# Four stores at the end, K/V loads earlier in the stream, and buffer slots that retire during w_down

## The chip, the cores and the metric

The kernel runs on the 8 cores of one Trainium2 chip, the same program on each, and every core computes 64 of the 512 latent tokens. The metric is the device time in microseconds of the slowest core; shown times are medians over runs.

## The reference

One layer of a diffusion transformer for 512 latent tokens of width 2048 with 256 context tokens, all in float32:

```
mod = silu(c) @ w_ada + b_ada            # six vectors of 2048; the same for c_ctx
h  = rms_norm(x) * (1 + sc1) + sh1       # the context likewise
p  = h @ w_in                            # K/V columns, A and B queries, conv columns
y  = concat(global attention A, windowed attention B, gated short conv) @ w_out
x  = x + gt1 * rms_norm(y)
h2 = rms_norm(x) * (1 + sc2) + sh2
x  = x + gt2 * rms_norm((silu(h2 @ w_gate) * (h2 @ w_up)) @ w_down)
```

w_ada is 2048 x 12288, w_in 2048 x 5120, w_out 2048 x 2048, w_gate and w_up 2048 x 5632, w_down 5632 x 2048. Each core reads all the weights, some 297 MB, as K and V of every token are computed on each core and only the rest is cut by tokens.

## The kernel before

**Units and loads.** The weights stream through SBUF once. A unit is one load of weights and the PE work on it. Units 0 to 15 are wide loads of two adaLN blocks (2 MB each) into five wide buffers; then come, as `("w", u)`, four K/V units for heads of group B (U_KV = 16 on), four for group A (U_A = 20 on), 16 query units (U_Q = 24 on), 16 conv units (U_C = 40), 16 of w_out (U_O = 56), 96 of w_gate and w_up (U_G = 72), and w_down (U_D = 168): 42 full units and four of half the size, so that the two output banks can end one after the other. The other four adaLN blocks come as 64 items `("a", n)` of 1 MB, which DVE multiplies and adds up in `ada_steps` (L743 to L762), one instruction of 128x2048 per item, first step of a block at L759, others at L761.

**The order of the stream.** SP issues all of these loads, in the order of `stream()` (L70 to L79): `ADA_BEFORE[u]` (L66, L67) says how many adaLN items go ahead of unit u. Items are counted here from unit 0, which is item 0.

**Slots.** From unit 16 on each load goes to one of 19 slots of 8 KB per partition. `SLOT_LIVES` (L87 to L90) gives each slot its life: the unit from which it is free, the unit at which its life ends, and what must be over before its first load (for instance the wide buffer under it was used, or the x tiles, or the K/V work). `rings()` (L134 to L152) is the planner: for each item it takes, of the slots alive at that place, the one whose last content it expects to be used first, by `expected()` (L115 to L131) and the table `UNIT_TAKES` (L98), and it notes that content as the one to wait for. SP waits for exactly that before it issues the load (L424 to L446): `unit_used` counts PE's finished units, `ada_used` DVE's finished steps. So a reuse distance of 16 means that a load is issued once the item 16 places before it has been used. In w_gate, w_up and w_down all of 16 slots are alive, up to the end.

**PE.** `kv_unit` (L1036 to L1050) does the K/V units; behind the second and third of group A `ada_columns` (L1052 to L1059) sums two finished adaLN blocks into columns and raises `ada_sum`. DVE adds the bias to them at L817 (`mod2`) and raises `mod_add`, for which PE waits at L1101 ahead of the query units, whose output uses the same PSUM bank. In DVE's own order the add stands behind `ada_steps(ADA_AT_KEYS)`, 56 steps (L815), and the K normalisation and rotary work of group A follows. `halves` (L991 to L998) does the query, w_out, gate, up and w_down units.

**The end.** After the last w_down unit ACT squares the two banks (L681), PE adds up the sums, DVE forms the reciprocal root and writes the result into x1 (L978), raising `o_made` once per half of the columns. x1 is [128, 1024]: partitions 0 to 63 hold the first 1024 columns of the 64 tokens, partitions 64 to 127 the last 1024. SP stores it with two DMAs (L471 to L475):

```
for n in range(2):
    sp.wait_ge(o_made, n + 1)
    c = BANK * n
    sp.dma_start(out.rearrange("t (h n) -> h t n", h=2)[:, :, c:c + BANK], x1[:, c:c + BANK]).then_inc(stored, 16)
sp.wait_ge(stored, 32)
```

Of the kernel before, what the change touches and what calls it, by code (L numbers as in the profile page):

```python
# [31 lines left out]
BANK = 512  # L32
HALF = D // 2


U_KV = KC
U_A = U_KV + 4
U_Q = U_A + 4
U_C = U_Q + KC
U_O = U_C + KC  # L40
U_ATT = U_C + 8
U_G = U_O + KC

GROUPS = ((0, 2048), (2048, 2048), (4096, 1536))
U_D = U_G + 2 * KC * len(GROUPS)

U_LAST = U_D + FFN // P - 2
U_END = U_LAST + 4
# [14 lines left out]

ADA_BLOCKS = (3, 4, 2, 5)
ADA_END = len(ADA_BLOCKS) * KC
ADA_BEFORE = {U_KV + 1: 6, U_KV + 2: 6, U_KV + 3: 5, U_A: 6, U_A + 1: 7, U_A + 2: 8, U_A + 3: 8, U_Q: 8}  # L66
ADA_BEFORE.update({U_Q + n: 2 for n in (1, 2, 3, 4, 5)})  # L67


def stream():  # L70

    order, n = [], 0
    for u in range(U_END):
        for _ in range(ADA_BEFORE.get(u, 0)):
            order.append(("a", n))
# [8 lines left out]

WIDE = 5
WIDE_LAST = [max(u for u in range(U_KV) if u % WIDE == n) for n in range(WIDE)]
SLOT_LIVES = ([(s, U_KV, U_END, WIDE_LAST[s // 2]) for s in range(8)] +  # L87
              [(s, U_KV + 1, U_A + 2, "x_used") for s in (14, 16, 17, 18, 19)] +
              [(s, U_Q + 2, U_END, "kv_used") for s in (11, 12, 13)] + [(9, U_Q + 3, U_END, "ada_first_used")] +
              [(s, U_O + 6, U_END, "attended") for s in (14, 15)] + [(s, U_G + 2, U_END, "gate_used") for s in (8, 10)])  # L90

ADA_AT_KEYS = 56


# [37 lines left out]
def rings():  # L134

    slot, fill, before, fills = {}, {}, {}, {}
    used = expected()
    place = {item: n for n, item in enumerate(STREAM)}
    place["w", U_END] = len(STREAM)
    gates = {"x_used": used["w", KC - 2], "kv_used": used["w", U_Q - 1], "ada_first_used": used["w", U_A + 2],  # L140
             "attended": used["w", U_ATT + 7], "gate_used": used["w", U_O + 2]}
    lives = [[s, place["w", first] - 1, place["w", end], ("life", gate),
              gates[gate] if gate in gates else used["w", gate]] for s, first, end, gate in SLOT_LIVES]
    for n, item in enumerate(STREAM):
        if item[0] == "w" and item[1] < U_KV:
            continue
        life = min((v for v in lives if v[1] < n < v[2]), key=lambda v: v[4])
        s, _free, _, last, _when = life
        fills[s] = fills.get(s, 0) + 1
        slot[item], fill[item], before[item] = s, fills[s], last  # L150
        life[1], life[3], life[4] = n, item, used[item]
    return slot, fill, before  # L152


SLOT, FILL, BEFORE = rings()
X_ADA = sum(n for u, n in ADA_BEFORE.items() if u <= U_A + 2)

# [30 lines left out]
def hybrid_block(nc, a, out):  # L188
# [5 lines left out]
    def sem(name):  # L194
        return ctx.enter_context(nc.semaphore(name))

    with ctx:
# [47 lines left out]
        x1 = sb("x1", [P, HALF], R_X + 12288)  # L245
# [137 lines left out]
        o_made = sem("o_made")  # L383
        dchain = sem("dchain")
        stored = sem("stored")
# [6 lines left out]
        def half_rows(h):  # L392
            return slice(OWN * h, OWN * h + OWN)
# [20 lines left out]
        @block.sync  # L414
        def _(sp):
            for u in range(U_KV):
                n = u % WIDE
                if u >= WIDE:
                    sp.wait_ge(unit_used, u - WIDE + 1)
                if u < TT:  # L420
                    src = a["x"][P * u:P * u + P, :] if u < 4 else a["ctx"][P * (u - 4):P * (u - 4) + P, :]
                    sp.dma_start(xtok[:, u, :], src).then_inc(x_in[u], 16)
                sp.dma_start(wide[n][:], v_ada[:, u, 0:2 * D]).then_inc(wide_in[n], 16)
            for item in STREAM[U_KV:]:  # L424
                kind, u = item
                s = SLOT[item]
                before, n = BEFORE[item]
                if before == "a":
                    sp.wait_ge(ada_used, n + 1)
                elif before == "w":  # L430
                    sp.wait_ge(unit_used, n + 1)
                elif isinstance(n, int):
                    sp.wait_ge(unit_used, n + 1)
                elif n == "x_used":
                    sp.wait_ge(x_turned, 4 * TT)
                elif n == "kv_used":
                    sp.wait_ge(unit_used, U_Q)
                    sp.wait_ge(own_done, 1)
                elif n == "ada_first_used":
                    sp.wait_ge(ada_sum, 2)  # L440
                elif n == "attended":
                    sp.wait_ge(o_done, len(TILES))
                elif n == "gate_used":
                    sp.wait_ge(g_row, 2)
                to = stage[s]
                load = lambda dst, src: sp.dma_start(dst, src).then_inc(stage_in[s], 16)  # L446
                if kind == "a":
                    b, k = divmod(u, KC)
                    n = D * ADA_BLOCKS[b]
                    load(to[:, :], v_ada[:, k, n:n + D])  # L450
                elif u < U_Q:
                    b, q = divmod(u - U_KV, 4)
                    n = BANK * (1 - b)
                    load(to[:, :].rearrange("p (k n) -> p k n", k=4), v_in[:, 4 * q:4 * q + 4, n:n + BANK])
                elif u < U_O:
                    b, k = divmod(u - U_Q, KC)
                    n = 2 * BANK + QC * b
                    load(to[:, 0:QC], v_in[:, k, n:n + QC])
                elif u < U_G:
                    load(to[:, :], v_out[:, u - U_O, :])  # L460
                elif u < U_D:
                    g, k = divmod(u - U_G, KC)
                    n, width = GROUPS[g // 2]
                    load(to[:, 0:width], (v_gate, v_up)[g % 2][:, k, n:n + width])
                elif u < U_LAST:
                    load(to[:, :], v_down[:, u - U_D, :])
                else:
                    b, k = divmod(u - U_LAST, 2)
                    src = v_down[:, U_LAST - U_D + k, :].rearrange("p (h b n) -> p h b n", h=2, b=2)[:, :, b, :]
                    load(to[:, 0:HALF].rearrange("p (h n) -> p h n", h=2), src)  # L470
            for n in range(2):  # L471
                sp.wait_ge(o_made, n + 1)
                c = BANK * n
                sp.dma_start(out.rearrange("t (h n) -> h t n", h=2)[:, :, c:c + BANK], x1[:, c:c + BANK]).then_inc(stored, 16)
            sp.wait_ge(stored, 32)  # L475


        @block.gpsimd
# [35 lines left out]
        def _(act):  # L514
# [3 lines left out]
            def sqrt_(use, dst, src):  # L518
                act.wait_ge(rms, RSQRT_STEPS * use + 1)
                nc.scalar.activation(dst, src, ACT.Sqrt).then_inc(rms, 1)  # L520
# [144 lines left out]
            for h in range(2):  # L665
                c = slice(HALF * h, HALF * h + HALF)
# [28 lines left out]
            for g, (first, width) in enumerate(GROUPS):  # L695
                n = width // 4
# [11 lines left out]
            load_table(0, ACT.Sqrt)  # L708
            squares(2, lambda b: PS[:, F_BANK + b, :], fjunk, f_sq, last=True)
            sqrt_(USE_F, tss[:, 2, 3:4], tss[:, 2, 2:3])  # L710


        @block.vector
        def _(dve):
# [28 lines left out]
            def ada_steps(count):  # L743
                for _ in range(count):
                    n = taken[0]
                    taken[0] += 1
                    b, k = divmod(n, KC)
                    s = (acc, acc_first, acc_gate, acc)[b]
                    w = stage[SLOT["a", n]]
                    dve.wait_ge(stage_in[SLOT["a", n]], 16 * FILL["a", n])  # L750
                    if n:
                        dve.wait_ge(ada_used, n)
                    if k == 0:

                        if b in (0, 2):
                            dve.wait_ge(unit_used, U_KV)
                        if b == 3:
                            dve.wait_ge(ada_sum, 1)
                        nc.vector.tensor_scalar(s[:], w[:], sil[:, k:k + 1], None, ALU.mult).then_inc(ada_used, 1)  # L759
                    else:  # L760
                        nc.vector.scalar_tensor_tensor(s[:], w[:], sil[:, k:k + 1], s[:], ALU.mult, ALU.add)\  # L761
                            .then_inc(ada_used, 1)  # L762
# [48 lines left out]
            for t in range(3, TT):  # L811
                keep_x(t)
            keep_rows()
            first_mods()
            ada_steps(ADA_AT_KEYS)  # L815
            dve.wait_ge(ada_sum, 2)
            nc.vector.tensor_tensor(mod2[:].rearrange("p b k -> p (b k)"), PS[:, COLS_BANK, 0:2 * KC], colA[:, 3 * KC:5 * KC],  # L817
                                    ALU.add).then_inc(mod_add, 1)
            dve.wait_ge(table_in, 16 * N_TABLE)
            dve.wait_ge(ksq, 1)  # L820
            link(nc.vector.tensor_reduce(kss[:, 0, :], ks1[:].rearrange("p t h n -> p (t h) n"), AX.X, ALU.add))
# [129 lines left out]
            for n in range(2):  # L951
                c = slice(4 * n, 4 * n + 4)
# [5 lines left out]
            for g, (first, width) in enumerate(GROUPS):  # L958
                n = width // 4
# [368 lines left out]
```

## Time and profile before

| | before |
|---|---|
| median of 3 runs | 918.5 us (918.1 to 918.74) |
| profiled execution, its own time | 924.94 us |
| its span (slowest core, first to last instruction) | 922.9 us |
| spans of the 8 cores | 909.3 to 922.9 us |
| PE busy | 634.3 us (69%) |
| DVE busy | 213.9 us (23%) |
| ACT busy | 98.8 us (11%) |
| DMA moved | 298.30 MB, mean 323 GB/s |
| chain that ended last, by engine | DMA 78%, PE 13%, DVE 4% |

Times in the rows are microseconds from the first instruction of the core. The profile is of core 0 where nothing else is said. The DMA share of a stretch is the mean busy share of the core's 16 DMA engines, so one engine alone is 0.0625; shares a little over 1 are an effect of how pieces are counted into short stretches. PEclk is the granted TensorE clock as a share of full speed. In a timeline the brackets give the idle time before an instruction and what ended it.

### The profile page before, as it was taken

The page shows a single profiled execution, that of the slowest core. Times are in us where ns is not written, and L with a number is a line of the kernel's source. Part 1 is how long each engine was busy: PE and PEld are TensorE (multiplying, and loading weights), DVE is VectorE, ACT ScalarE, POOL GpSimd, SP SyncE. Part 2 cuts the span into 40 slices and gives each one's busy share as a digit, 9 for nine tenths or more (in the row PEclk, how much of TensorE's full clock was granted, in tenths as well). Part 3 has the DMA queues.
Part 4 walks back from the last instruction along what each step waited for, and adds up shares of the span by engine and source line. Part 5 has one row for each costly group of instructions (what it writes and reads, how often), then busy time and mean ns, then how long its engine had stood idle before and what let it go on. Part 6 is the DMA issues. An engine that isn't in the chain of part 4 may idle for free.

```text
span 922.9 us, 6345 instructions; the slowest of 8 cores (909.3 to 922.9 us)
## 1 busy us (share of the span) xinstructions
PE 634.3 (69%) x2721; PEld 229.3 (25%) x2721; DVE 213.9 (23%) x217; ACT 98.8 (11%) x153; POOL 17.8 (2%) x25
## 2 busy tenths in 40 slices
PE   1467456887998955669998875666666666566662
PEld 0123112333344521214532421111112221111110
DVE  0011015646766579222222100000001000000001
ACT  1541016001000010013311000000000000000000
POOL 2000000000040000000000000000000000000000
PEclk9868878888997886799999899999999999999997
DMA  8999999999999999999999999999999999999980
GB/s 276 329 334 344 331 319 311 333 328 329 329 334 328 317 332 320 331 338 333 342 330 336 341 343 326 344 342 341 335 338 343 324 339 342 337 339 342 343 275 28
DMA packets 47391, 298.30 MB, mean 323 GB/s; under 512 B 5072, under 2 KB 7036, under 8 KB 20740
## 3 DMA queue, kind: packets, MB, share of 16 engines
q1 hardware_dynamic: 44740, 296.24, 95.4%
q10 hardware_dynamic: 2304, 1.64, 0.8%
q8 instruction: 21, 0.34, 0.1%
q0 software_dynamic: 320, 0.03, 0.0%
q14 instruction: 6, 0.05, 0.0%
HBM read 297.36 MB, written 0.52 MB: 323 GB/s over the span
## 4 chain that ended last, share of the span: by engine, by line
DMA 78%; PE 13%; DVE 4%; SPq 1%; ACT 1%; issue 0%; ACTq 0%; DVEq 0%
DMA stage<-in_w_ada 21%; DMA stage<-in_w_down 16%; DMA stage<-in_w_gate 13%; DMA wide<-in_w_ada 11%; DMA stage<-in_w_up 10%; PE PS L997 6%; DMA stage<-in_w_in 5%; PE PS L1081 2%; DMA rows<-in_b_ada 2%; DVE acc L761 2%; SPq L446 1%; PE PS L1019 1%; PE PS L1154 1%; PE PS L1183 1%; PE PS L1122 1%; DVE acc_gate L761 1%
## 5 line engine op out<-in xcount | busy, mean ns | idle before, releaser
L997 PE MATMUL PS<-stage,h 128*64 128x512 f32 (+1 forms) x768 | 169.7, 568 | 83.3 <-DMA stage<-in_w_up 49.2
L1043 PE MATMUL PS<-stage,xT 128*128 128x512 f32 x320 | 155.7, 650 | 28.3 <-DMA stage<-in_w_in 26.3
L997 PE MATMUL PS<-stage,hid 128*64 128x512 f32 x336 | 81.4, 605 | 47.8 <-DMA stage<-in_w_down 47.8
L997 PEld LDWEIGHTS PS<-stage,h 128*64 128x64 f32 x768 | 48.1, 136 | 201.5 <-DMA stage<-in_w_up 80.7
L1043 PEld LDWEIGHTS PS<-stage,xT 128*128 128x128 f32 x320 | 66.3, 210 | 116.0 <-issue 91.0
L1019 PE MATMUL PS<-wide,silp 128*32 128x512 f32 x256 | 50.0, 923 | 43.7 <-DMA wide<-in_w_ada 42.8
L761 DVE SCALAR_TENSOR_TENSOR acc<-stage,sil,acc 128x2048 f32<-128x2048 f32 x30 | 70.5, 2351 | 38.1 <-DMA stage<-in_w_ada 37.5
L963 DVE COPY both<-PS 128x1024 f32<-128x1024 f32 (+1 forms) x3 | 3.4, 1136 | 241.5 <-PE PS L997 241.5
L997 PE MATMUL PS<-stage,own 128*64 128x384 f32 x128 | 31.9, 642 | 33.5 <-DMA stage<-in_w_in 22.9
L997 PEld LDWEIGHTS PS<-stage,hid 128*64 128x64 f32 x336 | 20.5, 136 | 107.7 <-DMA stage<-in_w_down 79.6
L761 DVE SCALAR_TENSOR_TENSOR acc_first<-stage,sil,acc_first 128x2048 f32<-128x2048 f32 x15 | 35.6, 2370 | 27.8 <-DMA stage<-in_w_ada 27.4
L761 DVE SCALAR_TENSOR_TENSOR acc_gate<-stage,sil,acc_gate 128x2048 f32<-128x2048 f32 x15 | 35.3, 2352 | 19.5 <-DMA stage<-in_w_ada 19.1
L1081 PE MATMUL PS<-stage,own 128*32 128x512 f32 (+1 forms) x256 | 30.4, 596 | 4.7 <-DMA stage<-in_w_in 4.7
L936 DVE TENSOR_TENSOR yg<-PS,grow 128x512 f32<-128x512 f32 x4 | 2.7, 688 | 127.9 <-ACT fjunk L681 126.4
L997 PE MATMUL PS<-stage,oT 128*64 128x512 f32 x128 | 28.8, 597 | 0.0
L1019 PEld LDWEIGHTS PS<-wide,silp 128*32 128x32 f32 x256 | 8.7, 143 | 76.4 <-DMA wide<-in_w_ada 57.9
L516 ACT ACTIVATE both<-PS 128x1024 f32<-128x1024 f32 (+1 forms) x3 | 2.9, 953 | 206.9 <-PE PS L997 206.9
L997 PEld LDWEIGHTS PS<-stage,own 128*64 128x64 f32 x128 | 10.3, 172 | 53.6 <-DMA stage<-in_w_in 32.2
L681 ACT ACTIVATE fjunk<-PS 128x512 f32<-128x512 f32 x2 | 1.2, 597 | 163.6 <-PE PS L1266 163.6
L782 DVE COPY xT<-PS 128x512 f32<-128x512 f32 x12 | 8.3, 692 | 44.3 <-PE PS L1010 44.3
L1010 PE MATMUL PS<-ident,xtok 128*128 128x128 f32 x96 | 15.3, 305 | 3.4 <-ACT xT L516 3.4
L584 ACT ACTIVATE xT<-xT,modc,gain 128x512 f32<-128x512 f32 x16 | 12.8, 800 | 41.4 <-DVE gain L801 41.4
(166 smaller groups left out, 320.0 us busy)
## 6 DMA issues: line engine op xcount, KB each, us to landing
stage<-in_w_ada SPq DMA_DIRECT2D x64, 1024.0 KB, 26.5
stage<-in_w_down SPq DMA_DIRECT2D x42, 1024.0 KB, 33.5
wide<-in_w_ada SPq DMA_DIRECT2D x16, 2048.0 KB, 31.3
stage<-in_w_gate SPq DMA_DIRECT2D x32, 1024.0 KB, 33.2
stage<-in_w_up SPq DMA_DIRECT2D x32, 1024.0 KB, 33.8
stage<-in_w_in SPq DMA_DIRECT2D x32, 768.0 KB, 26.1
stage<-in_w_out SPq DMA_DIRECT2D x16, 1024.0 KB, 25.4
stage<-in_w_gate SPq DMA_DIRECT2D x16, 768.0 KB, 27.5
```

The lines of the kernel that those rows point to most:

```text
L446: load = lambda dst, src: sp.dma_start(dst, src).then_inc(stage_in[s], 16)
L584: nc.scalar.activation(xT[:, k, 0:SEQ], xT[:, k, 0:SEQ], ACT.Identity, bias=modc[:, 0, k:k + 1], scale=gain[:, 0, k:k + 1]).then_inc(h_t, 1)
L761: nc.vector.scalar_tensor_tensor(s[:], w[:], sil[:, k:k + 1], s[:], ALU.mult, ALU.add)\
L782: nc.vector.tensor_copy(xT[:, 4 * c:4 * c + 4, P * t:P * t + P], PS[:, 5, :].rearrange("p (c n) -> p c n", c=4)).then_inc(x_kept_dve, 1)
L997: last = mm(PS[half_rows(h), bank + b, 0:n], x, w[:, c:c + n], start=start, stop=stop)
L1010: last = nc.tensor.transpose(PS[:, 4 + g % 2, P * i:P * i + P], xtok[:, t, n:n + P], ident[:])
L1019: last = mm(PS[32 * j:32 * j + 32, b, :], silp[:, u, :], wide[u % WIDE][:, c:c + BANK], start=(u == 0), stop=(u == KC - 1))
L1043: last = mm(PS[:, bank, :], xT[:, k, P * t:P * t + P], w[:, BANK * i:BANK * i + BANK], start=(k == 0), stop=(k == KC - 1))
L1081: last = mm(PS[rows_, C_BANK + b, :], x[part], w[:, BANK * n:BANK * n + BANK], start=(k == 0), stop=(k == KC - 1))
L1122: mm(PS[r:r + m, 4, BANK - w:BANK], q, kT[:, kv, k0:k0 + w], start=True, stop=True)
L1154: last = mm(PS[:, 3, r:r + m], values_of(kv, i, rows_), pt[j % 2][0:rows_, i, r:r + m], start=(i == 0), stop=(i == len(cs) - 1))
L1183: last = mm(PS[half_rows(h), bank + b, :], pick[0:8, v, h, :], vecs[0:8, BANK * b:BANK * b + BANK], start=start, stop=True)
```

## The change

It does four things. The final result is stored with four DMAs rather than two: SP stores the first 1024 columns of the tokens (partitions 0 to 63) and ACT the last 1024 (partitions 64 to 127), each in two pieces of 512 columns, with no rearranged pattern. The adaLN items are dealt out otherwise among the units, so that the K/V loads stand earlier in the stream. The `mod2` add moves from behind adaLN step 56 to behind step 50. And the slots' lives end one by one within w_down: two end at its first unit, two at unit 1, one at unit 5, three at units 9, 13 and 17, three at units 21, 25 and 29, and five live to the end.

```
--- before.py
+++ after.py
@@ -63,8 +63,8 @@
 
 ADA_BLOCKS = (3, 4, 2, 5)
 ADA_END = len(ADA_BLOCKS) * KC
-ADA_BEFORE = {U_KV + 1: 6, U_KV + 2: 6, U_KV + 3: 5, U_A: 6, U_A + 1: 7, U_A + 2: 8, U_A + 3: 8, U_Q: 8}
-ADA_BEFORE.update({U_Q + n: 2 for n in (1, 2, 3, 4, 5)})
+ADA_BEFORE = {U_KV + 1: 1, U_KV + 2: 4, U_KV + 3: 4, U_A: 8, U_A + 1: 9, U_A + 2: 8, U_A + 3: 8, U_Q: 8,
+              U_Q + 1: 6, U_Q + 3: 4, U_Q + 4: 2, U_Q + 5: 2}
 
 
 def stream():
@@ -84,13 +84,14 @@
 
 WIDE = 5
 WIDE_LAST = [max(u for u in range(U_KV) if u % WIDE == n) for n in range(WIDE)]
-SLOT_LIVES = ([(s, U_KV, U_END, WIDE_LAST[s // 2]) for s in range(8)] +
+SLOT_LIVES = ([(s, U_KV, U_END, WIDE_LAST[s // 2]) for s in range(5)] +
+              [(s, U_KV, U_D + 29 - 4 * n, WIDE_LAST[s // 2]) for n, s in enumerate((5, 6, 7))] +
               [(s, U_KV + 1, U_A + 2, "x_used") for s in (14, 16, 17, 18, 19)] +
-              [(s, U_Q + 2, U_END, "kv_used") for s in (11, 12, 13)] + [(9, U_Q + 3, U_END, "ada_first_used")] +
-              [(s, U_O + 6, U_END, "attended") for s in (14, 15)] + [(s, U_G + 2, U_END, "gate_used") for s in (8, 10)])
-
-
-
+              [(s, U_Q + 2, U_D + 17 - 4 * n, "kv_used") for n, s in enumerate((11, 12, 13))] +
+              [(9, U_Q + 3, U_D + 5, "ada_first_used")] +
+              [(s, U_O + 6, U_D + 1, "attended") for s in (14, 15)] + [(s, U_G + 2, U_D, "gate_used") for s in (8, 10)])
+
+ADA_AT_COLS = 50
 ADA_AT_KEYS = 56
 
 
@@ -471,8 +472,8 @@
             for n in range(2):
                 sp.wait_ge(o_made, n + 1)
                 c = BANK * n
-                sp.dma_start(out.rearrange("t (h n) -> h t n", h=2)[:, :, c:c + BANK], x1[:, c:c + BANK]).then_inc(stored, 16)
-            sp.wait_ge(stored, 32)
+                sp.dma_start(out[:, c:c + BANK], x1[half_rows(0), c:c + BANK]).then_inc(stored, 16)
+            sp.wait_ge(stored, 64)
 
 
         @block.gpsimd
@@ -708,6 +709,10 @@
             load_table(0, ACT.Sqrt)
             squares(2, lambda b: PS[:, F_BANK + b, :], fjunk, f_sq, last=True)
             sqrt_(USE_F, tss[:, 2, 3:4], tss[:, 2, 2:3])
+            for n in range(2):
+                act.wait_ge(o_made, n + 1)
+                c = BANK * n
+                act.dma_start(out[:, HALF + c:HALF + c + BANK], x1[half_rows(1), c:c + BANK]).then_inc(stored, 16)
 
 
         @block.vector
@@ -812,10 +817,11 @@
                 keep_x(t)
             keep_rows()
             first_mods()
-            ada_steps(ADA_AT_KEYS)
+            ada_steps(ADA_AT_COLS)
             dve.wait_ge(ada_sum, 2)
             nc.vector.tensor_tensor(mod2[:].rearrange("p b k -> p (b k)"), PS[:, COLS_BANK, 0:2 * KC], colA[:, 3 * KC:5 * KC],
                                     ALU.add).then_inc(mod_add, 1)
+            ada_steps(ADA_AT_KEYS - ADA_AT_COLS)
             dve.wait_ge(table_in, 16 * N_TABLE)
             dve.wait_ge(ksq, 1)
             link(nc.vector.tensor_reduce(kss[:, 0, :], ks1[:].rearrange("p t h n -> p (t h) n"), AX.X, ALU.add))
```

## Rows read from the trace of the kernel before

**Rows 1.** The cores: us from the first to the last instruction, mean granted TensorE clock.

```profile
core 0: 922.9 us, clock 0.917
...
core 5: 909.3 us, clock 0.913
```

**Rows 2.** The page: busy time of PE, and the share of SP's queue (q1).

```profile
PE 634.3 (69%) x2721; PEld 229.3 (25%) x2721; DVE 213.9 (23%) x217; ACT 98.8 (11%) x153; POOL 17.8 (2%) x25
...
q1 hardware_dynamic: 44740, 296.24, 95.4%
```

**Rows 3.** Stretches of core 0: from:to, length, busy by engine, PEclk, DMA share, GB/s.

```profile
140.00:320.00 180.00, 153.73 (x381) 69.31 (x380) 108.58 (x47) 16.73 (x29) 11.70 (x9) 0.88 0.98 325
...
420.00:880.00 460.00, 328.31 (x1613) 109.17 (x1613) 33.54 (x77) 30.15 (x57) 0.00 (x0) 0.99 1.00 338
```

**Rows 4.** The chain that ended last, at the end of core 0: start, us, what.

```profile
904.91 1.10 PE PS L1266 x4
```

**Rows 5.** Timelines: SP's queue (two rows), ACT's queue, DVE's last step.

```profile
745.23 146.91 SPq L446 DMA_DIRECT2D stage<-in_w_down  x46
909.41 1.26 SPq L474 DMA_DIRECT2D out<-x  x2
...
460.28 1.21 ACTq L664 DMA_DIRECT2D xown<-in_x  x2
...
908.63 1.42 DVE L978 SCALAR_TENSOR_TENSOR x<-yg,tss,x 128x512 f32<-128x512 f32 x2
```

**Rows 6.** Waits of SP's queue: us in total, times, longest.

```profile
SPq L197 <- DMA out<-x: 11.9, 1, 11.9
```

**Rows 7.** Stretches of core 0 during the stores, columns as in rows 3.

```profile
910.50:911.50 1.00, 0.00 (x0) 0.00 (x0) 0.00 (x0) 0.00 (x0) 0.00 (x0) 0.50 0.11 20
...
918.00:922.00 4.00, 0.00 (x0) 0.00 (x0) 0.00 (x0) 0.00 (x0) 0.00 (x0) 0.50 0.13 51
...
922.50:922.90 0.40, 0.00 (x0) 0.00 (x0) 0.00 (x0) 0.00 (x0) 0.00 (x0) 0.50 0.00 0
```

**Rows 8.** DMA issues of core 0: count, KB each, median us from issue to landing.

```profile
stage<-in_w_down SPq DMA_DIRECT2D x42, 1024.0 KB, 33.5
...
xown<-in_x ACTq DMA_DIRECT2D x2, 256.0 KB, 11.4
...
rows<-in_c ACTq DMA_DIRECT2D x1, 8.0 KB, 2.8
```

**Rows 9.** Timeline of PE in the K/V units: start, us, work, idle before.

```profile
162.57 17.07 PE L1043 MATMUL PS<-stage,xT 128*128 128x512 f32 x32 [8.12 <-DMA stage<-in_w_in]
...
306.17 4.47 PE L1057 MATMUL PS<-ones,acc_first 128*128 128x1 f32 x32
311.81 22.71 PE L1043 MATMUL PS<-stage,xT 128*128 128x512 f32 x48 [1.17 <-DMA stage<-in_w_in]
345.10 5.06 PE L997 MATMUL PS<-stage,own 128*64 128x384 f32 x16 [10.58 <-DVE mod L817]
```

**Rows 10.** Timeline of DVE, ada steps 48 to 50 and what follows.

```profile
320.10 1.28 DVE L759 TENSOR_SCALAR acc<-stage,sil 128x2048 f32<-128x2048 f32 x1
322.56 4.82 DVE L761 SCALAR_TENSOR_TENSOR acc<-stage,sil,acc 128x2048 f32<-128x2048 f32 x2 [1.18 <-DMA stage<-in_w_ada]
```

**Rows 11.** Stretches at 315 us, first core 0, then core 1, columns as in rows 3.

```profile
315.00:320.00 5.00, 5.00 (x12) 2.18 (x11) 4.56 (x2) 0.00 (x0) 0.00 (x0) 0.94 0.66 231
...
315.00:320.00 5.00, 5.00 (x13) 2.28 (x12) 3.64 (x2) 0.00 (x0) 0.00 (x0) 1.00 0.89 323
```

**Rows 12.** Stretches at the end of w_down on core 0, columns as in rows 3.

```profile
890.00:895.00 5.00, 2.97 (x16) 0.64 (x14) 0.00 (x0) 0.00 (x0) 0.00 (x0) 1.00 0.91 323
895.00:900.00 5.00, 4.01 (x18) 1.06 (x20) 0.00 (x0) 0.00 (x0) 0.00 (x0) 1.00 0.29 109
900.00:905.00 5.00, 4.60 (x22) 1.06 (x20) 0.69 (x1) 0.69 (x2) 0.00 (x0) 1.00 0.06 23
```

**Rows 13.** Timeline of PE, one unit of w_down, columns as in rows 9.

```profile
892.38 1.94 PE L997 MATMUL PS<-stage,hid 128*64 128x512 f32 x8 [1.45 <-DMA stage<-in_w_down]
```

## The prediction

> **What bounds the kernel now.** I read the spans of all cores first: core 0 is the slowest at 922.9 us and core 5 the fastest at 909.3 us [rows 1]. The profiled run took 924.94 us beside a median of 918.5 us, so the sum below is made against the span of 922.9 us and only its difference is carried to the median. Next the page's totals: PE is busy for 69% of the span, and SP's queue alone holds the 16 DMA engines for 95.4% of it [rows 2]. The reader should see in the stretches that the DMA share is 0.98 from 140 to 320 us and 1.00 from 420 to 880 us [rows 3]: weights arrive as fast as this core gets them, and the order of work matters only where that stream pauses or after it ends. The chain of waits says the same for w_down, and its last links say what is left: the last product ends at 906.0, a chain of small DVE and ACT steps behind it ends at 910.05 (908.63 plus 1.42), and nothing computes after that [rows 4, 5]. Yet the span ends at 922.9. Those 12.85 us are the two stores: SP issues them from 909.41, and then waits 11.9 us for them to land [rows 5, 6]. In those stretches the DMA share is 0.13 at 51 GB/s, which is two engines of 16, at 25.5 GB/s each [rows 7]. The old access pattern puts a dimension of two ahead of the 64 tokens.
>
> **The stores.** Now: 256 pieces of 2 KB on two engines, 128 each; at 25.5 GB/s one takes 0.080 us, so 128 take 10.3 us. The first bytes move between 910.5 and 911.5, so about 1.2 us after the first issue, the last before 922.5, and the end is 0.4 us later [rows 5, 7]. New: each of four stores has 64 rows of 2 KB as its slowest dimension. If a store reaches all 16 engines, each has four pieces, 0.32 us, and the last two stores together 0.64 us. SP issues its second half at 910.05, and ACT its own beside it on its own queue; an issue is 0.63 us on SP (1.26 for two) and 0.6 us on ACT (1.21 for two) [rows 5, 6]. Nothing is queued behind ACT's two waits, and SP's last wait for 64 replaces one for 32. The new end is 910.05 + 1.2 + 0.64 + 0.4 = 912.3, a gain of 10.6 us. No row shows an unhindered store of 64 rows, so I bound it: the nearest fast row is 2.8 us from issue to landing for a small load at the start; with 0.4 us the end is 913.25 and the gain 9.65. The slow end is 11.4 us, a 64-row load of 256 KB that shared the engines with the full stream [rows 8]: end 921.85, gain 1.05. By 904.9 no load is left to share with, so I stay near the fast rows and take 10.1 us. A gain above 10.6 has no source, as the first 910.05 us stand ahead of the stores.
>
> The rows show the share of two engines but not why, nor what 64 rows would get. The Trainium skill, page "DMA: Bandwidth & Descriptors", section "Why a DMA increments its semaphore by 16 and not by 1", states that a transfer is split over the largest number of engines, up to 16, that divides the slowest dimension of both sides: two for the old pattern, which these rows bear out, and 16 for the new. By it the end would be my 912.3 us. The same page ("Rules for kernel authors") speaks against splitting a transfer into two partition halves, as both already use the same engines and serialize; by that rule alone the split buys nothing, and it is a rival below.
>
> **K and V loads forward.** Items of SP's stream before (after) for the eight K/V loads: 16, 23, 30, 36, 43, 51, 60, 69 (16, 18, 23, 28, 37, 47, 56, 65), and the first Q load 78 (74); from item 94 on both orders are the same. Bytes and number of issues are the same. One load of 1.05 MB takes 3.10 us at 338 GB/s [rows 3], so the last four K/V loads arrive 12 us sooner. PE now waits ahead of each of the seven later units, 8.12 us at most and 1.17 us at least, and 10.58 us for mod2 ahead of Q [rows 9]; those gaps shrink, and PE ends K/V about 12 us earlier. DVE's mod2 add moves from behind ada step 56 to behind step 50. It waits there for the column sums, with six ada steps queued behind it; those sums are ready at 310.6 (306.17 + 4.47) and step 49 ends near 324.9, item 73 in both orders [rows 9, 10], so the wait costs nothing; its cover is 14 us. But PE's earlier end isn't on the path: after item 94 the stream is unchanged and full. What it can return is the one pause: share 0.66 at 315 to 320 us on core 0 (1.7 us), 0.89 on core 1 (0.55 us) [rows 11]. What it can cost: a K/V load that arrives early keeps its slot while PE works at the unit ahead, 17 to 23 us [rows 9], six or seven loads, and the planner still counts 6.4 and 8.7 us for them. Working its rule through both orders, the nearest reuse between items 64 and 85 is six items behind, before and after, with somewhat more sixes after. I bound this part by a gain of 1.7 us and a loss of 3.4 us (two more pauses), and take a gain of 0.3 us.
>
> **The slots in w_down.** No byte is added. The reuse distance falls from 16 to 14 at unit 2, 11 at unit 11, 9 at 14, 7 at 25 and 5 from unit 30: the last 12 full loads and four halves, 14 loads' worth. Does it starve the queue? A slot turns in the time to land, plus one unit on PE (1.94 us [rows 13]), plus an issue (some 0.63 us); five slots keep up if that is under 5 x 3.10 = 15.5 us, and four loads, 12.4 us, may stay queued. SP's last w_down issue now ends at 892.1 and the last load lands near 904.9, 12.8 us later [rows 4, 5], about that. What the limit can give: the engines don't end together. From 890 us the share is 0.91, 0.29 and 0.06, the last being one lone engine [rows 12]; the idle share sums to (0.09 + 0.71 + 0.94) x 5 = 8.7 us. That lone engine finishes last whatever the others do, but it runs faster while they idle: 338/16 = 21.1 GB/s per engine when all run [rows 3], 323/(0.91 x 16) = 22.2 at 0.91 and 109/(0.29 x 16) = 23.5 at 0.29. A shorter window makes the leading engines wait earlier, so the idle share is spread thin, where 9% of it buys 5%, rather than heaped at the end, where 71% buys 11%. Over the last 60 us some 4% is 2.4 us, against 1.3 us had now; I take 1.0 us. Bounds: nothing lost unless the queue empties (rival two), and 7.7 us if all engines ended together.
>
> **Sum.** 10.1 + 0.3 + 1.0 = 11.4 us: span 911.5, the profiled run about 913.5, the median 918.5 - 11.4 = **907.1 us**.
>
> **Rivals.** (1) A thinner supply in K/V or w_down eats a part: two more pauses like that at 315 us are 3.4 us, with no gain from w_down 1.3 us more: 911.8. For it: slots held longer in K/V. Against it: share 0.98 there now at distances of six and seven [rows 3]. Chance 0.15. (2) Slower: five slots starve w_down. Place: units 30 on. A load must land within 15.5 - 2.6 = 12.9 us of its issue. To lose all 11.4 us in 14 loads each must take 0.81 us more, so landing must take over 16.9 us; at 20 us the turn is 22.6/5 = 4.5 us, 1.4 x 14 = 20 us lost: 907.1 + 20 = 927. For it: w_down's median to landing is 33.5 us. Against: that is the time in a queue of some ten loads, and 2.8 us stands where the queue was short [rows 8]. Chance 0.04. (3) The split stores don't spread, or serialize: the end stays near 922.9 and only 1.3 us is gained, 917.2, within no change. The Trainium skill's rule on halves, named above, would give this time. Against it: the engines are idle in 14 of 16 parts [rows 7]. Chance 0.03. (4) The shorter window evens the engines out far better: 2 to 5 us more than taken, 903.6 at the middle. For it: 8.7 us of idle share. Against: the lone engine has its own bytes to move. Chance 0.16. (5) My forecast, 905 to 909.5: 0.62.
>
> **Numbers.** The range is the forecast with most of (4) and the half of (1) nearest to it: 903.5 to 911.5. A difference of 0.2%, 1.8 us, is about what a measurement of this kernel can tell from none. Faster by more: 0.62 + 0.15 + 0.16 = 0.93; within it: 0.03; slower: 0.04.
>
> **What would show it.** In the profile after: from DVE's last step to the end some 3 us instead of 12.85, with a DMA share well over 0.13; w_down's issue to landing falling towards 25 us and SP's waits on L997 growing while the share stays near 1.00 until the end; the taper from 890 us shorter; PE's K/V gaps smaller, its last K/V unit done near 322 us; the pause at 315 us smaller or moved. I am wrong if the stores still take 10 us, if the share in w_down drops below 0.97 before the last 20 us (rival two), or if new pauses stand between 180 and 350 us (rival one).

## The result, and the profile after

The changed kernel takes 909.06 us (median of 4, 908.52 to 909.88) against 918.62 us for the kernel before on the same chip: 9.6 us less, a ratio of 0.9901 with a 95% interval of 0.9888 to 0.9913. The forecast was 907.1 us in a range of 903.5 to 911.5. The changed kernel's profiled run took 909.88 us with a span of 907.9 us. The profiled run of before was 6.3 us over its own median, so the 15.0 us between the two spans overstate the gain; the gain is read from the medians and from stretches within each profile. Of all the runs below one is in a slow state and left out: a run of the late attention (f4) at 932.12 us, with cores 0 to 3 at mean clocks of 0.77 to 0.79.

The spans of the cores after (core, span, mean granted clock), beside [rows 1]:

```profile
core 0: 907.9 us, clock 0.869
core 1: 906.6 us, clock 0.869
core 2: 895.7 us, clock 0.862
...
core 6: 903.6 us, clock 0.899
core 7: 896.2 us, clock 0.903
```

The end of core 0 after: the timeline, one row each for DVE, SP's queue and ACT's queue, and then SP's last wait. They answer to [rows 5, 6].

```profile
903.04 1.41 DVE L984 SCALAR_TENSOR_TENSOR x<-yg,tss,x 128x512 f32<-128x512 f32 x2
903.81 1.19 SPq L475 DMA_DIRECT2D out<-x  x2
903.82 1.47 ACTq L715 DMA_DIRECT2D out<-x  x2
```

```profile
SPq L198 <- DMA out<-x: 2.5, 1, 2.5
```

DVE ends at 904.45 (903.04 + 1.41) and the span at 907.9: 3.45 us where there were 12.85. On the eight cores of each profile it is 3.2 to 3.5 us after and 12.8 to 13.0 before, in the mean 3.4 and 12.9. SP's wait is 2.5 us where it was 11.9. Stretches of that tail (from:to, length, busy of PE, PEld, DVE, ACT, POOL, PEclk, DMA share, GB/s), beside [rows 7]:

```profile
904.50:905.50 1.00, 0.00 (x0) 0.00 (x0) 0.00 (x0) 0.00 (x0) 0.00 (x0) 0.50 0.45 96
905.50:906.50 1.00, 0.00 (x0) 0.00 (x0) 0.00 (x0) 0.00 (x0) 0.00 (x0) 0.50 0.93 316
906.50:907.50 1.00, 0.00 (x0) 0.00 (x0) 0.00 (x0) 0.00 (x0) 0.00 (x0) 0.50 0.31 113
```

The share is 0.45, 0.93 and 0.31 where it was 0.13, and up to 316 GB/s move where there were 51. The shares add up to 1.69 us of all engines at work for all four stores.

The issues of w_down's full loads (KB, median us from issue to landing), beside the 33.5 us of [rows 8]:

```profile
stage<-in_w_down SPq DMA_DIRECT2D x42, 1024.0 KB, 25.8
```

The taper, beside [rows 12]:

```profile
885.00:890.00 5.00, 3.31 (x16) 0.69 (x12) 0.00 (x0) 0.00 (x0) 0.00 (x0) 1.00 0.99 310
890.00:895.00 5.00, 3.46 (x12) 0.84 (x14) 0.00 (x0) 0.00 (x0) 0.00 (x0) 0.77 0.94 294
895.00:900.00 5.00, 5.00 (x24) 1.53 (x20) 0.46 (x1) 0.69 (x2) 0.00 (x0) 0.89 0.50 182
900.00:905.00 5.00, 0.99 (x6) 0.52 (x4) 3.12 (x9) 0.89 (x3) 0.00 (x0) 0.79 0.00 0
```

Loads land sooner after their issue, as they are issued later, and the end of the stream is steeper: the idle share from 890 us to the last product (near 900.4 us) is (0.06 + 0.50) x 5 = 2.8 us, where it was 8.7. The stream stays full ahead of it, with 0.99 at 885 us.

The K/V stage looks other than forecast. One stretch of core 0, then PE's timeline, beside [rows 3, 9]:

```profile
140.00:320.00 180.00, 178.33 (x394) 77.92 (x393) 113.68 (x49) 16.54 (x29) 15.30 (x9) 0.80 0.98 329
```

```profile
175.21 17.09 PE L1049 MATMUL PS<-stage,xT 128*128 128x512 f32 x32
...
305.04 25.66 PE L1049 MATMUL PS<-stage,xT 128*128 128x512 f32 x48
330.63 1.81 PE L1003 MATMUL PS<-stage,own 128*64 128x384 f32 x8
343.64 4.47 PE L1003 MATMUL PS<-stage,own 128*64 128x384 f32 x16 [11.20 <-DMA stage<-in_w_in]
```

PE is busy for 178.33 us of 180, without the waits for loads that stood there, but the clock is 0.80 where it was 0.88. A unit of group B's 32 matmuls takes 17.09 us, as the one in [rows 9] did (17.07), but the last of group A takes 25.66 where it was 22.71. So PE ends K/V at 330.7, not near 322. Most stretches of ten or twenty microseconds from 160 to 330 us and from 380 to 460 us show a steady 0.81, a level between 1.2 and 2.4 GHz that no stretch of before shows as steady (between 340 and 380 us, where PE mostly waits, it is 0.5 to 0.6). The Trainium skill, page "TensorE: Matmul & The Clock Gate", Part 1, states that a peak-current limiter holds a whole die at 13/16 of the clock once three of its cores run dense matmuls. The value fits 0.81. The rest doesn't: from 420 to 460 us the cores at 0.81 are 0 to 5, the four of one die and two of the other, and in another profile of this kernel (g3 below) PE is busy from 140 to 200 us on all eight cores at 0.98 to 1.00.

And a new pause stands in the stream. Core 0 from 440 to 480 us, then core 7, and SP's longest waits on core 0 from 430 to 485 us (us in total, times, longest):

```profile
440.00:450.00 10.00, 10.00 (x72) 5.95 (x64) 2.40 (x8) 3.35 (x8) 0.00 (x0) 0.81 1.00 344
450.00:460.00 10.00, 10.00 (x69) 5.47 (x66) 2.28 (x7) 3.07 (x8) 0.00 (x0) 0.81 0.86 309
460.00:470.00 10.00, 10.00 (x57) 4.42 (x58) 0.61 (x2) 2.51 (x3) 0.00 (x0) 0.71 0.75 210
470.00:480.00 10.00, 10.00 (x48) 3.29 (x46) 4.80 (x17) 0.52 (x3) 0.00 (x0) 0.90 1.00 333
```

```profile
450.00:460.00 10.00, 10.00 (x52) 3.32 (x50) 4.80 (x17) 1.85 (x6) 0.00 (x0) 1.00 1.02 310
460.00:470.00 10.00, 10.00 (x48) 3.08 (x46) 1.23 (x1) 0.00 (x0) 0.00 (x0) 1.00 1.00 375
```

```profile
SPq L447 <- PE PS L1087: 37.0, 7, 7.1
```

On core 0 PE is busy all the time at 0.81, the share falls to 0.86 and 0.75, and SP waits for conv units (L1087): PE is late, its slots aren't free, and the stream stops. Cores 6 and 7, whose clock was back at 1.00 there, show no pause. From 420 to 500 us the idle share (one less the DMA share, times the length) adds up to 3.2 us in the mean of the eight cores, where it was 0.1 before. The order of the loads doesn't ask for that: from item 98 to the start of w_down the planner gives every load the same wait as before. Cores 0 and 1 end at 907.9 and 906.6 us together, where of every other pair of neighbours one core ends by 898.1; whether the pause did that isn't shown.

### The profile page after: what moved, and what is told of

Read it like the earlier page. It is cut to its first block, busy times and chain, and to the rows that moved or that the text cites. A ratio compares the mean times of both kernels' runs of the same rounds, so it can differ in the third digit from the quotient of the medians.

```text
span 907.9 us, 6347 instructions; the slowest of 8 cores (895.7 to 907.9 us)
## 1 busy us (share of the span) xinstructions
PE 670.1 (74%) x2721; PEld 243.3 (27%) x2721; DVE 216.9 (24%) x217; ACT 98.9 (11%) x153; POOL 21.4 (2%) x25
## 4 chain that ended last, share of the span: by engine, by line
DMA 76%; PE 17%; DVE 4%; SPq 1%; ACT 0%; issue 0%; DVEq 0%; ACTq 0%
DMA stage<-in_w_ada 22%; DMA stage<-in_w_up 17%; DMA stage<-in_w_down 13%; DMA wide<-in_w_ada 12%; PE PS L1003 8%; DMA stage<-in_w_gate 6%; DMA stage<-in_w_in 6%; PE PS L1087 3%; DVE acc L766 2%; PE PS L1160 1%; PE PS L1025 1%; PE PS L1189 1%; DVE acc_gate L766 1%; PE PS L1128 1%; DVE acc_first L766 1%; PE PS L1149 1%
## 5 line engine op out<-in xcount | busy, mean ns | idle before, releaser
L1049 PE MATMUL PS<-stage,xT 128*128 128x512 f32 x320 | 174.5, 716 | 3.7 <-ACT xT L587 2.1
L1049 PEld LDWEIGHTS PS<-stage,xT 128*128 128x128 f32 x320 | 72.0, 227 | 103.7 <-issue 99.9
L766 DVE SCALAR_TENSOR_TENSOR acc_first<-stage,sil,acc_first 128x2048 f32<-128x2048 f32 x15 | 37.8, 2520 | 20.3 <-DMA stage<-in_w_ada 19.8
L1087 PE MATMUL PS<-stage,own 128*32 128x512 f32 (+1 forms) x256 | 37.3, 720 | 2.3 <-DMA stage<-in_w_in 2.3
L585 ACT ACTIVATE xT<-xT,modc,gain 128x512 f32<-128x512 f32 x16 | 12.8, 800 | 40.9 <-DVE gain L806 40.9
## 6 DMA issues: line engine op xcount, KB each, us to landing
stage<-in_w_down SPq DMA_DIRECT2D x42, 1024.0 KB, 25.8
```

The lines of the kernel that those rows point to most:

```text
L585: nc.scalar.activation(xT[:, k, 0:SEQ], xT[:, k, 0:SEQ], ACT.Identity, bias=modc[:, 0, k:k + 1], scale=gain[:, 0, k:k + 1]).then_inc(h_t, 1)
L1049: last = mm(PS[:, bank, :], xT[:, k, P * t:P * t + P], w[:, BANK * i:BANK * i + BANK], start=(k == 0), stop=(k == KC - 1))
L1087: last = mm(PS[rows_, C_BANK + b, :], x[part], w[:, BANK * n:BANK * n + BANK], start=(k == 0), stop=(k == KC - 1))
```

## Experiments

A run's median moves by about a microsecond with the luck of which core is last. Within a pair of neighbours (0 and 1, 2 and 3, ...) one core ends ahead of the other, by 7.7 us in the median and by 5.9 to 9.4 us in half of all pairs. So beside the ratio the table gives the mean of the eight spans over all runs, less the same mean of before on the same chip, with its standard error (the runs' scatter over the root of their number, both sides). With four to six runs of most kernels such an error is itself rough, and a difference under twice its error isn't clear of noise. There were three chips: e1 to e4 ran on one (mean of before 911.06 us), f1 to f4 on a second (915.52), g3 to g6 on a third (915.25).

| run | ratio (95%) | mean of cores less before, us |
|---|---|---|
| stores (e1) | 0.9890 (0.9874 to 0.9905) | -9.8 ± 0.5 |
| stores, slots (e2) | 0.9889 (0.9872 to 0.9907) | -10.7 ± 0.6 |
| stores, K/V (e3) | 0.9910 (0.9895 to 0.9926) | -8.7 ± 0.5 |
| stores with 4 groups (e4) | 0.9927 (0.9907 to 0.9948) | -8.8 (two runs) |
| 62 and 2 rows (f1) | 1.0006 (0.9985 to 1.0026) | +0.4 ± 0.4 |
| five slots at once (f2) | 0.9868 (0.9839 to 0.9898) | -11.1 ± 0.5 |
| three slots (f3) | 0.9934 (0.9910 to 0.9959) | -5.9 ± 0.5 |
| late attention (f4) | 0.9962 (0.9944 to 0.9979) | -2.8 ± 0.3 |
| the changed kernel again (g3) | 0.9896 (0.9871 to 0.9921) | -9.0 ± 0.6 |
| stores, slots again (g4) | 0.9859 (0.9837 to 0.9880) | -11.3 ± 0.3 |
| and mod2 alone (g5) | 0.9875 (0.9849 to 0.9901) | -10.5 ± 0.4 |
| eight slots (g6) | 0.9877 (0.9854 to 0.9900) | -10.8 ± 0.3 |

**The stores alone (e1).** The kernel before with

```
-                sp.dma_start(out.rearrange("t (h n) -> h t n", h=2)[:, :, c:c + BANK], x1[:, c:c + BANK])
+                sp.dma_start(out[:, c:c + BANK], x1[half_rows(0), c:c + BANK])
...
+                act.dma_start(out[:, HALF + c:HALF + c + BANK], x1[half_rows(1), c:c + BANK])
```

> The kernel before with the four stores alone. Both theories: the tail from DVE's last step to the end falls from 12.85 us to about 3.45 us, as in the changed kernel, so the ratio is about 0.9898 (9.4 us less, near 909.2 us). If it is much less than 9 us gained, part of the tail's gain in the changed kernel came from somewhere else. PE's granted clock in 140 to 320 us and 420 to 465 us stays as before (about 0.9 and 1.00), as nothing ahead of the stores is changed.

908.96 us, 9.6 us less than before: as much as the whole change gave. Its tail (columns as above, core 3):

```profile
905.00:906.00 1.00, 0.00 (x0) 0.00 (x0) 0.33 (x1) 0.00 (x0) 0.00 (x0) 0.50 0.11 27
906.00:907.00 1.00, 0.00 (x0) 0.00 (x0) 0.00 (x0) 0.00 (x0) 0.00 (x0) 0.50 0.95 248
907.00:908.00 1.00, 0.00 (x0) 0.00 (x0) 0.00 (x0) 0.00 (x0) 0.00 (x0) 0.50 0.72 250
```

DVE ends at 905.33 and the span at 908.7, 3.4 us. The clock in 420 to 460 us was 1.00. In 140 to 320 us it was 0.84, less than the 0.88 of before, though nothing ahead of the stores is changed: the clock there varies without a change of the kernel.

**Stores and slots (e2).** `SLOT_LIVES` of the changed kernel put into e1; the rest as before.

> Four stores and the slots that retire in w_down, K/V loads and mod2 as before. Theory A (the K/V order costs some 4 us through PE's lower clock and a pause of the DMA stream at 440 to 470 us, and the shorter window in w_down gives about as much back): 904 to 906 us, ratio 0.984 to 0.987, clock 1.00 and DMA share 1.00 in 420 to 465 us. Theory B (both other parts do nothing that can be measured): the same as the stores alone, 909 us, within 1 us.

908.51 us. In the mean of the cores 0.9 ± 0.6 us less than e1, which isn't clear of noise: theory A's 4 us aren't there, theory B was nearer. In the mean of the profiles' cores the idle share from 870 us to the last product is 4.4 us where e1 has 6.8.

**Stores and K/V order (e3).** The changed kernel with `SLOT_LIVES` of before.

> Four stores and the K/V order with mod2 behind step 50, all 16 slots alive to the end. Theory A: 912 to 914 us, ratio 0.993 to 0.996, with a granted clock of 0.81 in K/V and in 420 to 465 us on most cores and a DMA share of 0.85 to 0.95 in 440 to 480 us. Theory B: 909 us, within 1 us, whatever the clock.

910.36 us, 1.1 ± 0.5 us above e1 in the mean of the cores. The loss has the sign of theory A and a quarter of its size. But on this chip the profiled run had the full clock from 420 us on and no pause behind it, so the path of theory A wasn't put to the test. One of the six runs had cores 0 to 3 at mean clocks of 0.80 to 0.84. It was the fastest, 909.01 us, and those four cores ended no later than the other four (899.9 us in the mean, against 902.1), so a low clock doesn't have to cost time. Here PE did end K/V early. Core 6, PE's last K/V unit and its first two query units:

```profile
300.48 24.16 PE L1049 MATMUL PS<-stage,xT 128*128 128x512 f32 x48
325.25 1.51 PE L1003 MATMUL PS<-stage,own 128*64 128x384 f32 x8 [0.62 <-DMA stage<-in_w_in]
344.94 0.91 PE L1003 MATMUL PS<-stage,own 128*64 128x384 f32 x2 [18.18 <-DMA stage<-in_w_in]
```

In the mean of the profiles' cores K/V ends at 319.8 us, where e1 has 332.6. PE then waits for the next loads, 18.18 us ahead of the second query unit here, and starts w_out at 455.9 us, as in e1 (455.8).

**Four groups of tokens (e4).** Four stores, all on SP, with `.rearrange("(a t) n -> a t n", a=4)` on the DRAM side.

> The kernel before with four stores of 64 rows, all from SP, whose DRAM side is written as 4 groups of 16 tokens, so that its slowest dimension is four. If the slowest dimension sets the number of engines (the Trainium skill, page DMA: Bandwidth & Descriptors, section Why a DMA increments its semaphore by 16 and not by 1): DMA share 0.25 and about 100 GB/s in the tail; 64 pieces on each of four engines at 0.080 us are 5.1 us, tail about 1.2 + 5.1 + 0.4 + up to 0.6 = 7 us. Rival, the split in four stores alone is what helps: the tail is 3.5 to 5 us and the share well over 0.3.

```profile
907.00:908.00 1.00, 0.00 (x0) 0.00 (x0) 0.08 (x1) 0.00 (x0) 0.00 (x0) 0.60 0.38 88
908.00:909.00 1.00, 0.00 (x0) 0.00 (x0) 0.00 (x0) 0.00 (x0) 0.00 (x0) 0.50 0.84 201
909.00:910.00 1.00, 0.00 (x0) 0.00 (x0) 0.00 (x0) 0.00 (x0) 0.00 (x0) 0.50 0.89 209
```

The share is 0.84 and 0.89, not 0.25: the dimensions of 4 and 16 are evenly spaced and so describe the same rows as one of 64. Whether something on the way merged them stays open, so this run is no test of how many engines four groups get. It does show that SP alone can issue all four: the tail is 3.9 us (907.08 to 911.0), 0.5 us more than with ACT's help.

**62 rows and 2 rows (f1).** e1 with each store cut in two:

```
+                for t0, t1 in ((0, 62), (62, 64)):
+                    sp.dma_start(out[t0:t1, c:c + BANK], x1[t0:t1, c:c + BANK]).then_inc(stored, 16)
```

and the same on ACT.

> The stores-alone kernel with each of its four stores cut into one of 62 rows and one of 2 rows, the same bytes. If the rows of the slowest dimension set the number of engines by their largest divisor up to 16, both pieces get two engines: DMA share 0.13 and about 50 GB/s in the tail, 128 pieces of 2 KB on each engine, tail some 12 to 14 us, time near 918 to 920 us, all of the stores' gain lost. Rival, a plain row pattern is spread over all engines whatever its count: tail 4 to 5 us, share well over 0.5.

```profile
908.00:912.00 4.00, 0.00 (x0) 0.00 (x0) 0.00 (x0) 0.00 (x0) 0.00 (x0) 0.50 0.12 36
912.00:916.00 4.00, 0.00 (x0) 0.00 (x0) 0.00 (x0) 0.00 (x0) 0.00 (x0) 0.50 0.13 51
916.00:920.00 4.00, 0.00 (x0) 0.00 (x0) 0.00 (x0) 0.00 (x0) 0.00 (x0) 0.50 0.10 40
```

The share is back at 0.13 and 51 GB/s, the tail at 13.0 us, the ratio at 1.0006, though the bytes, the queues and the rows' size are those of e1. So the number of rows decides: the largest divisor up to 16 of 62 and of 2 is two, that of 64 is 16. This settles the store term. It is what the Trainium skill states (page "DMA: Bandwidth & Descriptors", section "Why a DMA increments its semaphore by 16 and not by 1"). Its rule on partition halves does not apply here: it speaks of halves that both use all 16 engines, and the old store used two.

**Five slots at once (f2).** e2 with all other slots ending at U_D.

> Stores and slots, K/V order as before, but all slots except five end at the first unit of w_down, so that the reuse distance is five from unit 4 on instead of from unit 30 on. Theory 'short window evens the engines out and costs nothing': the mean over the eight cores stays within 1.5 us of the stores-and-slots kernel (900.4 us) or falls by up to 2 us, DMA share 0.97 or more in w_down. Rival 'five slots starve': 38 loads at five slots, more than 3 us slower, share in w_down below 0.95.

```profile
stage<-in_w_down SPq DMA_DIRECT2D x42, 1024.0 KB, 13.3
```

0.9868, and in the mean of the cores as good as e2 and g4 (-11.1 against -10.7 and -11.3). Landing falls to 13.3 us, so a slot turns in 13.3 + 1.94 + 0.65 = 15.9 us, about five loads' time (5 x 3.10 = 15.5). Five slots feed w_down; only behind the switch, from 750 to 780 us, did the share fall, to 0.94 on core 1.

**Three slots (f3).** e2 with slots 3 and 4 ending at units 31 and 32.

> Stores and slots, with two more slots ending at units 31 and 32 of w_down: the last 13 loads have a reuse distance of three. A slot turns in landing time + 1.94 + some 0.65 us; three slots keep up only if that is under 3 x 3.1 = 9.3 us, so if a load lands within 6.7 us. A load alone on 16 engines needs some 3.1 + 1.2 us, but the engines' spread adds to that. Theory: it starves, 0.3 to 1.5 us per load over 11 loads' worth, 3 to 15 us slower, with shares of 0.7 to 0.95 after 850 us. Rival: the spread collapses to nothing in a short window, and the time stays within 1.5 us.

```profile
840.00:850.00 10.00, 6.80 (x30) 1.55 (x26) 0.00 (x0) 0.00 (x0) 0.00 (x0) 1.00 1.00 362
850.00:860.00 10.00, 7.75 (x32) 1.94 (x32) 0.00 (x0) 0.00 (x0) 0.00 (x0) 1.00 0.74 271
...
870.00:880.00 10.00, 6.74 (x26) 1.88 (x24) 0.00 (x0) 0.00 (x0) 0.00 (x0) 0.83 0.83 278
...
890.00:900.00 10.00, 7.08 (x26) 1.93 (x24) 0.00 (x0) 0.00 (x0) 0.00 (x0) 0.83 0.69 234
```

0.9934, 5.2 ± 0.6 us above f2 on the same chip (4.8 above e2 in the difference of the means to before). Here the stream does starve, with shares of 0.74, 0.83 and 0.69 at 850, 870 and 890 us. So what rival two describes can happen, but its point lies between five and three slots.

**Late attention (f4).** e2 with

```
                 c_unit(U_ATT + i - 1)
+                for _ in range(3 if i < len(TILES) else 0):
+                    mm(PS[:, 2, :], ident[:], rawA[:, 0, :], start=True, stop=True)
```

> The stores-and-slots kernel with 18 matmuls of 128x512 f32 added in the attention stage (three behind each of six conv units, into a bank that nothing reads), some 0.5 us each at full clock, so PE ends that stage some 9 to 11 us later; no load is changed. Theory 'a late PE there holds the slots and makes the pause seen at 450 to 470 us in the changed kernel's profile': share 0.7 to 0.9 between 450 and 475 us on all cores, mean over the cores 3 to 7 us up (903.5 to 907.5 us). Rival 'PE has slack there and the pause came from elsewhere': share stays at 1.00, time within 1.5 us of 908.5 us.

```profile
440.00:450.00 10.00, 10.00 (x63) 5.07 (x63) 2.33 (x8) 4.04 (x9) 0.00 (x0) 1.00 1.00 362
450.00:460.00 10.00, 10.00 (x59) 6.08 (x58) 2.09 (x6) 2.32 (x6) 0.00 (x0) 1.00 0.56 208
460.00:470.00 10.00, 10.00 (x61) 5.44 (x59) 1.98 (x6) 2.96 (x8) 0.00 (x0) 1.00 0.50 196
470.00:480.00 10.00, 10.00 (x78) 4.66 (x79) 0.91 (x3) 2.08 (x4) 0.00 (x0) 1.00 0.49 162
```

```profile
SPq L446 <- PE PS L1085: 42.7, 7, 8.4
```

At a clock of 1.00, and with no load changed, the pause appears and is deeper than in the changed kernel's profile; SP waits for conv units again (window 440 to 485 us). The edit held PE longer than was expected: three of the added products take 2.84 us, six times that is 17 us, and PE starts w_out at 473.6 us in the mean of the cores, where f2 on the same chip has 458.0. The changed kernel's profile has 462.8 where before has 459.3, so this run makes a much later PE than the one it is to explain. It cost 8.3 ± 0.5 us against f2 (7.9 in the difference of the means, against e2), above the 3 to 7 expected, though the idle share on core 3 adds up to (0.44 + 0.50 + 0.51) x 10 = 14.5 us and from 420 to 500 us to 13.0 us in the mean of the cores. Where the rest comes back isn't shown. So PE being late in this stage is enough to make the pause. That the clock of 0.81 made it late in the changed kernel's profile is inferred: there the cores at 0.81 pause and those at 1.00 don't, and the profiled runs of e3 and g3, with the same loads in this stage and a clock of 1.00, have no pause.

**The changed kernel again (g3), beside stores and slots (g4).**

> The changed kernel, on the chip on which the stores-and-slots kernel runs beside it. Theory 'the K/V order with the earlier mod2 costs about 1 us': the mean over the eight cores is 0.5 to 2 us above that of the stores-and-slots kernel, with more PE time at a granted clock of 0.81 in 140 to 320 us. Rival 'no effect of its own': within 0.4 us.

> Four stores and the slots of the changed kernel, K/V order and mod2 as before, as the comparison for the other three of this call. Against before: ratio 0.988 to 0.990, mean over the cores 10.2 to 11.2 us below that of before.

g4's ratio is 0.9859, a bit below the band that was expected, and g3's 0.9896: in the mean of the cores the K/V part costs 2.4 ± 0.7 us. But on this chip no core of g3's or g4's profiled run stays at 0.81 for two stretches of 20 us in a row between 140 and 480 us. The slowest core of g3, then its last K/V unit and first query units:

```profile
140.00:320.00 180.00, 155.09 (x401) 69.64 (x400) 108.73 (x47) 14.69 (x26) 12.36 (x9) 0.91 0.99 324
440.00:480.00 40.00, 39.84 (x271) 19.04 (x272) 12.16 (x38) 10.69 (x25) 0.00 (x0) 1.00 1.00 332
```

```profile
300.94 23.69 PE L1049 MATMUL PS<-stage,xT 128*128 128x512 f32 x48 [3.03 <-DMA stage<-in_w_in]
326.97 2.70 PE L1003 MATMUL PS<-stage,own 128*64 128x384 f32 x8 [2.33 <-DMA stage<-in_w_in]
346.67 4.11 PE L1003 MATMUL PS<-stage,own 128*64 128x384 f32 x12 [17.00 <-DMA stage<-in_w_in]
```

It has 0.91 in K/V, 1.00 in 440 to 480 us and no pause, and yet the cost is larger than in e3. The part of the theory that put the cost down to the clock fell.

The profiles also say what the cost is not. Up to 870 us, in the mean of the cores, the idle share adds up to 9.2 us in g3 and 8.4 in g4, to 8.2 in e3 and 9.3 in e1. The K/V order adds 0.8 us of pauses in one pair and takes 1.1 us off in the other, so pauses don't explain its cost. What differs is what moves at the same share: by 870 us 288.7 MB in g3 against 290.3 in g4, and 291.7 in e3 against 292.0 in e1. These are single profiles, and g3's run (918.28 us) is 4.7 us over its median, so the size is rough.

**mod2 alone (g5).** g4 with the add behind step 50:

```
-            ada_steps(ADA_AT_KEYS)
+            ada_steps(ADA_AT_COLS)
...
+            ada_steps(ADA_AT_KEYS - ADA_AT_COLS)
```

> The stores-and-slots kernel with mod2 behind ada step 50 instead of 56, K/V order as before. In that order the column sums are ready long before step 50, so PE may start the query units some 18 us earlier than now, as soon as their first load is in. Theory 'mod2 costs nothing and gives nothing': mean over the cores within 0.5 us of the stores-and-slots kernel. Rival 'the cost of the K/V part comes with mod2': 0.8 to 2 us above it.

0.8 ± 0.5 us above g4: between the theories and not clear of noise. PE starts the query units at 333.0 us in the mean of the cores instead of 341.2, 8 us earlier rather than 18.

**Eight slots from w_gate on (g6).** f2 with slots 8 to 15 ending at U_G + 20.

> Four stores, K/V order as before; the slots fall from 16 to eight at unit 20 of w_gate and to five at the first unit of w_down. If a short window costs nothing and makes the engines finish more evenly, it is at least as fast as the stores-and-slots kernel, mean over the cores 0 to 1.5 us below it, with a DMA share of 0.99 or more between 560 and 860 us. Rival 'eight slots thin the stream where gate and up units change banks': 1 to 4 us above, with shares below 0.98 there.

0.5 ± 0.3 us above g4: no gain left in a shorter window, and no harm that counts.

## Why the forecast held, and where it didn't

The time lies in the range and the sign is right, and the term that carries the sum, the stores, had the right mechanism. It was 0.7 us too large, the slots' term fits but isn't told from nothing, and the K/V term had the wrong sign. The sum is 2.0 us off, about what these misses add up to, so no luck of cancelling made it fit.

- **The stores: 10.1 us forecast, 9.4 measured in the profile (12.85 less 3.45), 9.8 ± 0.5 in the mean of the cores of e1.** The mechanism was right. Mis-sized was the last summand: I let only the last two stores move after the last issue, 0.64 us, but all four were still on their way, and together they hold the engines for 1.69 us.
- **The slots: 1.0 us forecast, 0.9 ± 0.6 measured (e2 less e1).** The idle share at the end fell by 2.4 us in the mean of the cores (6.8 in e1, 4.4 in e2), and about 0.9 came back. That agrees with the reasoning of the forecast, that the lone engine has its own bytes to move, but an effect of nothing fits the runs nearly as well. Rival (4) fell, and f2 and g6 show that a still shorter window adds nothing.
- **K and V forward: a gain of 0.3 us forecast, a loss of 1.1 ± 0.5 (e3 less e1) and 2.4 ± 0.7 us (g3 less g4) measured.** I had written that "those gaps shrink, and PE ends K/V about 12 us earlier". Where the clock held, that came true in the mean of the profiles' cores: 319.8 us in e3 against 332.6 in e1, 320.5 in g3 against 330.1 in g4. In the changed kernel's own profile, at 0.81, PE ended K/V 4 us earlier only (330.7 against 334.5 on core 0; 327.6 against 330.9 in the mean). That PE's earlier end isn't on the path held too: it starts w_out no sooner (455.9 against 455.8, and 460.7 against 457.4). The step that failed is the return, "the one pause" at 315 us. In the changed kernel's profile it moved to 300 us rather than going away:

```profile
300.00:305.00 5.00, 5.00 (x34) 4.39 (x33) 4.09 (x2) 0.00 (x0) 0.00 (x0) 0.81 0.75 301
315.00:320.00 5.00, 5.00 (x10) 2.01 (x10) 2.92 (x3) 0.00 (x0) 0.00 (x0) 0.81 0.99 327
```

  From 140 to 340 us the idle share adds up to 2.6 us in g3 and 2.5 in g4, to 2.5 in e3 and 3.0 in e1, so at most 0.5 us of pause came back, and pauses, which the forecast priced as the loss, aren't what cost time in e3 and g3 either. Fewer bytes moved at the same share; why is open. It isn't the low clock, as g3 shows, and mod2 has 0.8 ± 0.5 us of it.
- **A reading that was wrong:** I wrote that the planner "still counts 6.4 and 8.7 us" for K/V units that take 17 to 23. Its table counts in loads, as `expected()` adds it to a count of loads; 6.4 and 8.7 loads of 3.10 us are 20 and 27 us, so the table is right, and this was no reason for rival (1).
- **The rivals:** (1) came about in the changed kernel's profile only, with the pause at 440 to 480 us, which stands outside the 180 to 350 us that the forecast named for it; in e3 and g3 the loss is there without it. (2), starving at five slots, didn't happen, as f2 shows over the whole of w_down; f3 shows it at three. (3) is what f1 brings about by its row count.

Two other terms of "what would show it" came as written: the landing near 25 us (25.8) and the shorter taper. The last K/V unit near 322 us did not (330.7).

The version that beats both kernels is stores and slots without the K/V order: 0.9889 and 0.9859 on two chips, where the changed kernel had 0.9896 on the second.

## What to carry to other kernels

When a kernel's last wait is a store, read the DMA share of that stretch first: 0.13 is two engines of 16, and the cure is the count of rows in the slowest dimension, not fewer or larger transfers. On a stream of loads that is always full, moving work ahead of need gave nothing here and cost 1.1 and 2.4 us, by a path that stays open; what can stop the stream is PE giving its slots back late, as the late attention showed. A window of five loads was enough here, where a unit of work takes two thirds of a load's time (1.94 of 3.10 us), and it should be cut only as far as a slot's turn (landing, use, issue) stays within the window.

## What was not expected of the hardware

- A steady granted clock of 0.81 in K/V and attention with all cores' PE dense, in one profile; on another chip the same kernel's profile (g3) shows 0.91 in K/V on core 2 and no such level, and 0.98 to 1.00 from 140 to 200 us with PE busy on all eight cores.
- A low clock without a longer time: in one run of e3 cores 0 to 3 had 0.80 to 0.84 and ended at 899.9 us in the mean, and cores 4 to 7 had 0.88 to 0.90 and ended at 902.1.
- The two cores of a pair end 7.7 us apart in the median over all runs (half of the pairs 5.9 to 9.4), either one ahead: in e1's profile 895.0 and 904.5, 893.4 and 908.7, 905.8 and 895.5, 904.2 and 897.8 us.
- A DMA pause with 13.0 us of idle share in the mean of the cores (14.5 on core 3) cost 8.3 ± 0.5 us (f4 less f2).
